# A new order of work on three engines between the gate projections and the matrix-decay heads

### What does this kernel compute?

```python
hl = modulate(rmsnorm(xl, norm1_g), mod_l[0], mod_l[1])
hc = modulate(rmsnorm(xc, norm1_g), mod_c[0], mod_c[1])
fl, fc = mixer_inputs(hl, p, grid_rows), mixer_inputs(hc, p, None)   # u = h @ w_in, then three groups of heads:
# GLA: q, k, v, output gate, log decays from log_sigmoid(low @ w + b)
# RWKV-7 (matrix decay): token shift of u, r, k, v; decays exp(-c * sigmoid(z)); kk = k * rsqrt(sum(k * k)); a, gate
# SSD (state space): xbc = silu(conv(xbc)); dt = softplus(...); y = (C B^T * exp(cum_t - cum_s)) @ (x * dt) + states
(gla_c, gla_l), (rw_c, rw_l), (ssd_c, ssd_l) = token_mixers(fc, fl)  # both directions, context first, then latents
xl = xl + mod_l[2] * mixer_output(fl, gla_l, rw_l, ssd_l, p)         # three norms, gates, concat @ w_out
hl = modulate(rmsnorm(xl, norm2_g), mod_l[3], mod_l[4])
xl = xl + mod_l[5] * moe(hl, p)                                      # top 4 of 32 experts, 1024 -> 2 x 1024 -> 1024
return rmsnorm(xl, final_norm_g)
```

### What was edited?

PE's order is new from GLA level 5 on: the context states of GLA (`gS`) move from level 5 to level 7, `Bt` to level 5, `decay_logits` ahead of most state-space work, `running_sums(q + 2)` ahead of `head_pair(q)`, and so each `head_pair` one slot later. `yp{q}` alternates between groups 4 and 3. The four clamps of a head leave VectorE and become `Relu` activations with `scale=-1` on ScalarE, followed by `Exp` with `scale=-1`; the `dc` group is freed by two reads of ScalarE in place of four of both engines. The first product of the token shifts `rk`, `rr`, `sg` and `rv`, and the copy of `st`, also go from VectorE to ScalarE. The two inverse roots share one `Ln` and one `Exp` phase. The orders of DVE and ACT follow PE's. The diff, cut to its core; what is left out inside the PE part moves unchanged into the helpers `head_sums` (`cc`), `sums_as_rows` (`cs`), `gla_out` (`go`), `gla_states` (`gS`) and `head_states` (`st`), and the bodies of `score_masks`, `weights`, `gather_heads` and `decay_bias` on DVE are unchanged too:

```diff
...
-    t += [("B", 0, 1), ("C", 1, 1), ("ada1", 4, 1), ("mt1", 4, 1), ("xs0", 0, 1), ("xs1", 1, 1), ("gS", 3, 1), ("z0", 0, 1), ("z1", 1, 1)]
+    t += [("B", 0, 1), ("C", 1, 1), ("ada1", 4, 1), ("mt1", 4, 1), ("xs0", 0, 1), ("xs1", 1, 1)]
...
-    t += [("Bt", 3, 1), ("sc", 0, 1), ("rk", 1, 1), ("cc", 3, 1), ("cs", 3, 1), ("ada2", 4, 1), ("mt2", 4, 1), ("go", 3, 1), ("xst0", 2, 1), ("rr", 0, 1),
-          ("gn", 3, 1), ("xst1", 2, 1), ("sg", 1, 1)]
-    t += [("st", 1, 1), ("rv", 0, 1), ("rkn", 3, 1), ("rz0", 1, 1), ("rz1", 1, 1), ("ra", 1, 1), ("rg", 1, 1), ("rvt", 0, 1), ("cr", 1, 1)]
+    t += [("z0", 0, 1), ("z1", 1, 1), ("Bt", 3, 1), ("gS", 3, 1), ("rk", 1, 1), ("sc", 0, 1), ("cc", 3, 1), ("xst0", 2, 1), ("go", 3, 1), ("xst1", 2, 1)]
+    t += [("ada2", 4, 1), ("mt2", 4, 1), ("rz0", 1, 1), ("cs", 3, 1), ("rz1", 1, 1), ("rr", 0, 1), ("gn", 3, 1), ("st", 1, 1), ("sg", 1, 1), ("rkn", 1, 1)]
+    t += [("rv", 0, 1), ("ra", 1, 1), ("rg", 1, 1), ("cr", 1, 1), ("rvt", 0, 1)]
     for q in range(4):
-        t += [(f"dc{q}", 2, 4), (f"yp{q}", 3, 1)]
+        t += [(f"dc{q}", 2, 2), (f"yp{q}", 4 - q % 2, 1)]
...
             level_exp(7)
-            gate_silu(0)
             conv_end("xs0")
-            conv_end("xs1")
-            gate_silu(1)
...
+            gate_silu(0)
+            gate_silu(1)
+            def shift_start(name, c, *dsts):
+                R.arrived(act, name)
+                for j, (dst, m, n) in enumerate(dsts):
+                    act.activation(dst[0:m, :], pair(name)[0:m, 512 * j:512 * j + n], ACT.Copy, scale=muc[0:m, c + j:c + j + 1]).then_inc(shift_init, 1)
             def head_exponents(q):
...
                     h, dc = 2 * q + hh, pair(f"dc{q}")[:, 512 * hh:512 * hh + 512]
                     act.activation(WD[:, h % 4, F_OFF], dc[:, 128:256], ACT.Exp, bias=cumc[:, 2, h:h + 1])
                     act.activation(WD[:, h % 4, B_OFF], dc[:, 256:384], ACT.Exp, bias=cumc[:, 3, 8 + h:9 + h])
+                    e = WD[:, h % 4, F_2:F_OFF]
+                    for i, (u, d) in enumerate(((2, 0), (3, 0), (2, 1), (3, 1))):
+                        ins = act.activation(e[:, i], dc[:, P * i:P * i + P], ACT.Relu, scale=-1.0, bias=sums_at[:, u, 8 * d + h:8 * d + h + 1])
+                    step(ins)
                     R.drained(f"dc{q}", act.activation(CI[:, h % 4], dc, ACT.Exp))
-                for hh in range(2):
-                    h = 2 * q + hh
-                    R.partly(act, f"dc{q}", 3 + hh)
-                    act.activation(WD[:, h % 4, F_2:F_OFF], WD[:, h % 4, F_2:F_OFF], ACT.Exp).then_inc(E_ready, 1)
+                    settle()
+                    act.activation(e, e, ACT.Exp, scale=-1.0).then_inc(E_ready, 1)
+            R.arrived(act, "cc")
+            act.activation(wct.rearrange("p a b -> p (a b)"), pair("cc")[:, 0:32], ACT.Exp).then_inc(ctx_w, 1)
+            shift_start("rk", 2, (kT[:, 0, :], P, NT), (kT[:, 1, :], P, NT))
+            R.arrived(act, "xst0")
+            R.drained("xst0", act.copy(xtk.rearrange("p a b -> p (a b)"), pair("xst0")))
+            R.arrived(act, "cs")
+            R.drained("cs", act.copy(sum_rows[0:64].rearrange("p a b -> p (a b)"), pair("cs", 512)[0:64]))
+            R.emptied(act, "cc")
             head_exponents(0)
-            head_exponents(1)
-            R.emptied(act, "sg")
-            act.activation(sgT[0:64, :], sgT[0:64, :], ACT.Sigmoid).then_inc(gate_sig, 1)
             R.emptied(act, "rz1")
             act.activation(lw, lw, ACT.Sigmoid).then_inc(rz_sig, 1)
+            R.arrived(act, "st")
+            R.drained("st", act.copy(Sst, pair("st").rearrange("p (a b) -> p a b", a=2)))
+            head_exponents(1)
+            shift_start("rr", 0, (rT[:, 0, :], P, L), (rT[:, 1, :], P, L))
+            shift_start("sg", 7, (sgT, 64, L))
+            head_exponents(2)
+            R.emptied(act, "gn")
+            step(act.activation(gsq, gsq, ACT.Ln))
+            R.emptied(act, "rkn")
+            step(act.activation(ktmp[0], ktmp[0], ACT.Ln))
+            settle()
+            act.activation(gsq, gsq, ACT.Exp, scale=-0.5).then_inc(gn_std, 1)
+            act.activation(ktmp[0], ktmp[0], ACT.Exp, scale=-0.5).then_inc(kk_norm, 1)
+            head_exponents(3)
             R.arrived(act, "ra")
             for c in range(2):
                 ins = act.activation(ba[:, c, :], pair("ra")[:, 512 * c:512 * c + 512], ACT.Sigmoid,
...
                 if c == 0:
                     step(ins)
             R.drained("ra", ins)
-            R.emptied(act, "rkn")
-            inverse_root(ktmp[1], ktmp[1]).then_inc(kk_norm, 1)
-            head_exponents(2)
+            R.emptied(act, "sg")
+            act.activation(sgT[0:64, :], sgT[0:64, :], ACT.Sigmoid).then_inc(gate_sig, 1)
+            shift_start("rv", 4, (vT[:, 0, :], P, NT), (vT[:, 1, :], P, NT))
+            R.arrived(act, "rg")
+            R.drained("rg", act.copy(rgt.rearrange("p a b -> p (a b)"), pair("rg", 512)))
             R.arrived(act, "rvt")
             R.drained("rvt", act.copy(Vt.rearrange("p a b -> p (a b)"), pair("rvt")))
-            head_exponents(3)
...
                 for j, (dst, m, n) in enumerate(dsts):
                     src = pair(name)[0:m, 512 * j:512 * j + n]
-                    run(dve.tensor_scalar(dst[0:m, :], src, muc[0:m, c + j:c + j + 1], None, ALU.mult))
+                    if name == "ll":
+                        run(dve.tensor_scalar(dst[0:m, :], src, muc[0:m, c + j:c + j + 1], None, ALU.mult))
+                    else:
+                        dve.wait_ge(shift_init, shifts_at[name] + len(dsts))
                     add_neighbours(dst[0:m, :], src, n, [(-1, B(c + j)[0:m, :]), (1, B(8 + c + j)[0:m, :])], name, j == len(dsts) - 1)
...
             convolve(3, "xs1")
             level_out(dve, 5)
-            R.arrived(dve, "gS")
-            R.drained("gS", dve.tensor_tensor(gSt, pair("gS", 512).rearrange("p (a b) -> p a b", a=2),
-                                              Cb(C_GBLK, 2).unsqueeze(1).to_broadcast([P, 2, 256]), ALU.mult))
             level_keys(6)
             level_out(dve, 6)
             level_keys(7)
             level_out(dve, 7)
-            R.arrived(dve, "sc")
-            sc = pair("sc").rearrange("p (g s t) -> p g s t", g=2, s=2)
...
-            R.drained("sc", ins)
+            R.arrived(dve, "gS")
+            R.drained("gS", dve.tensor_tensor(gSt, pair("gS", 512).rearrange("p (a b) -> p a b", a=2),
+                                              Cb(C_GBLK, 2).unsqueeze(1).to_broadcast([P, 2, 256]), ALU.mult))
             modulation_row(2)
-            level_out(dve, 8)
             R.arrived(dve, "cc")
             dve.wait_ge(ctx_w, 1)
+            step(dve.tensor_copy(sums_at.rearrange("p a b -> p (a b)"), pair("cc", 64)))
             R.drained("cc", dve.tensor_scalar(cumc.rearrange("p a b -> p (a b)"), pair("cc", 64), -1.0, None, ALU.mult))
...
+            level_out(dve, 8)
+            step(dve.tensor_tensor(wct, wct, dtk[:, 0:2, :], ALU.mult))
+            score_masks()
+            shift("rk", 2, (kT[:, 0, :], P, NT), (kT[:, 1, :], P, NT))
             R.arrived(dve, "go")
             R.drained("go", dve.tensor_copy(gO.rearrange("p a b -> p (a b)"), pair("go", 512)))
-            R.emptied(dve, "go")
-            dve.tensor_tensor(gsq, gO, gO, ALU.mult).then_inc(gsq_ready, 1)
-            modulation(2)
-            step(dve.scalar_tensor_tensor(out=A2, in0=mod[:, 32:40, 0], scalar=1.0, in1=pc[:, 72:80], op0=ALU.add, op1=ALU.mult))
-            shift("rk", 2, (kT[:, 0, :], P, NT), (kT[:, 1, :], P, NT))
-            R.arrived(dve, "gn")
-            R.drained("gn", dve.tensor_scalar(gsq.rearrange("p a b -> p (a b)"), pair("gn", 512), 1.0 / 64, EPS, ALU.mult, ALU.add))
-            R.emptied(dve, "xst0")
...
-                    ins.then_inc(xw_ready, 1)
             R.arrived(dve, "xst1")
...
             R.drained("xst1", ins)
+            decay_bias(0)
+            R.emptied(dve, "go")
+            dve.tensor_tensor(gsq, gO, gO, ALU.mult).then_inc(gsq_ready, 1)
+            modulation(2)
+            step(dve.scalar_tensor_tensor(out=A2, in0=mod[:, 32:40, 0], scalar=1.0, in1=pc[:, 72:80], op0=ALU.add, op1=ALU.mult))
+            R.emptied(dve, "xst0")
+            settle()
...
+                    ins.then_inc(xw_ready, 1)
+            decay_bias(1)
+            R.emptied(dve, "rk")
+            for c in range(2):
+                step(dve.tensor_scalar(kk[:, c, :], kT[:, c, :], B(18 + c), None, ALU.mult))
+            dve.wait_ge(conv_silu, 4)
+            weights(0)
+            settle()
+            dve.tensor_tensor(ktmp[0], kk, kk, ALU.mult).then_inc(kk_sq, 1)
+            R.arrived(dve, "gn")
+            R.drained("gn", dve.tensor_scalar(gsq.rearrange("p a b -> p (a b)"), pair("gn", 512), 1.0 / 64, EPS, ALU.mult, ALU.add))
+            shift("rr", 0, (rT[:, 0, :], P, L), (rT[:, 1, :], P, L))
+            shift("sg", 7, (sgT, 64, L))
+            R.arrived(dve, "rkn")
```

(239 more changed lines are left out.)

115 lines of the change are left out of this document (30 added, 85 removed).

### What does the profiler show before the change?

How to read it: one execution, slowest core, us unless ns; L and a number is a source line. 1 busy time by engine, 2 the same in 40 slices (tenths; PEclk the granted TensorE clock), 3 DMA queues, 4 the chain that set the end, 5 groups by cost and what they waited for, 6 DMA issues and landing times.

```text
span 1406.2 us, 21227 instructions
## 1 busy us (share of the span) xinstructions
PE 1285.0 (91%) x9058; PEld 592.5 (42%) x9058; DVE 377.8 (27%) x905; ACT 252.8 (18%) x560; POOL 33.5 (2%) x72
## 2 busy tenths in 40 slices
PE   5999998768879999999999999999999999999997
PEld 3455555347767633333333333333333333333333
DVE  1314426474533312111211121112111211121112
ACT  2322102434332311010101010101010111011001
POOL 0020000001200000000000000000000000000000
PEclk9999999779999999999999999999999999999999
DMA  9653510021035699999999999999999999999994
GB/s 387 281 206 116 213 68 1 10 108 66 3 123 209 257 423 427 428 427 427 426 428 429 427 428 428 429 428 427 429 428 427 427 428 425 429 426 427 427 427 179
DMA packets 33481, 453.95 MB, mean 323 GB/s; under 512 B 3744, under 2 KB 4000, under 8 KB 4352
## 3 DMA queue, kind: packets, MB, share of 16 engines
q1 hardware_dynamic: 33408, 452.86, 76.8%
HBM read 451.79 MB, written 1.05 MB: 322 GB/s over the span
## 4 chain that ended last, share of the span: by engine, by line
PE 78%; DVE 9%; DMA 9%; issue 2%; ACT 1%; DVEq 0%; SPq 0%
PE PS L1830 75%; DMA arena<-in_moe_w_gu 8%; PE PS L2618 1%; DVE arena L1724 1%; DVE arena L1235 1%; DMA arena<-in_ada_first 1%; DVE arena L1730 1%; DVE arena L1727 1%; PE PS L2609 1%; DMA arena<-in_ada_rest 1%; DVE arena L1723 1%; DVE arena L1401 0%; PE PS L2268 0%; DVE arena L1507 0%; DVE arena L1495 0%
## 5 line engine op out<-in xcount | busy, mean ns | idle before, releaser
L1830 PE MATMUL PS<-arena 128*64 128x512 f32 (+12 forms) x8738 | 1245.1, 427 | 74.5 <-issue 15.0
L1830 PEld LDWEIGHTS PS<-arena 128*64 128x64 f32 (+6 forms) x8738 | 560.2, 150 | 710.1 <-issue 626.1
L1723 DVE TENSOR_SCALAR arena<-PS 128x256 f32<-128x256 f32 x64 | 38.6, 603 | 512.0 <-PE PS L1830 512.0
L1081 ACT ACTIVATE arena<-arena 128x256 f32<-128x256 f32 x64 | 26.7, 417 | 486.1 <-DVE arena L1723 486.1
L1752 DVE TENSOR_TENSOR arena<-PS,arena 128x512 f32<-128x512 f32 x32 | 22.2, 692 | 214.1 <-PE PS L1830 214.1
L1091 ACT COPY arena<-PS 128x256 f32<-128x256 f32 x32 | 11.9, 373 | 275.4 <-PE PS L2609 275.4
L2618 PE MATMUL PS<-arena 128*128 128x128 f32 x128 | 26.3, 287 | 32.3 <-DVE arena L1730 32.2
L1072 ACT ACTIVATE arena<-PS,arena 128x128 f32<-128x128 f32 x128 | 48.1, 456 | 35.5 <-PE PS L1830 35.5
L2618 PEld LDWEIGHTS PS<-arena 128*128 128x128 f32 x128 | 14.4, 142 | 58.8 <-DVE arena L1730 42.7
L1724 DVE TENSOR_SCALAR arena<-PS 128x256 f32<-128x256 f32 x64 | 39.1, 610 | 0.0
L1507 DVE COPY arena<-PS 128x384 f32<-128x384 f32 (+2 forms) x48 | 23.1, 488 | 57.9 <-PE PS L1830 57.6
(11 more groups left out here) (245 smaller groups left out, 356.2 us busy)
## 6 DMA issues: line engine op xcount, KB each, us to landing
arena<-in_moe_w_gu SPq DMA_DIRECT2D x128, 2048.0 KB, 25.8
arena<-in_moe_w_down SPq DMA_DIRECT2D x64, 2048.0 KB, 27.2
arena<-in_ada_rest SPq DMA_DIRECT2D x16, 1024.0 KB, 6.7
arena<-in_w_in SPq DMA_DIRECT2D x5, 2048.0 KB, 8.5
arena<-in_ada_first SPq DMA_DIRECT2D x4, 2048.0 KB, 19.0
arena<-in_w_out SPq DMA_DIRECT2D x4, 1024.0 KB, 6.0
arena<-in_tokens SPq DMA_DIRECT2D x1, 2048.0 KB, 8.0
arena<-in_w_in SPq DMA_DIRECT2D x1, 1536.0 KB, 10.8
```

Of the source, the lines that this page charges most:

```text
L1081: act.activation(sgm[:, 256 * half:256 * half + 256], glu[:, 256 * half:256 * half + 256], ACT.Sigmoid, scale=ALPHA).then_inc(sig_ready, 1)
L1723: dve.tensor_scalar(by_rest(glu), of_half(0), LIMIT, None, ALU.min).then_inc(glu_ready, 1)
L1830: ins = pe.matmul(out, lhsT, rhs, start=start, stop=stop, skip_group_check=skip)
```

### How fast was the old version?

| | us |
|---|---|
| median of 3 runs | 1400.68 (1400.44 to 1407.96) |
| the profiled execution: its own time / its span | 1408.04 / 1406.2 |
| PE busy in the span | 1285.0 (91%) |
| DVE busy | 377.8 (27%) |
| ACT busy | 252.8 (18%) |
| mean granted TensorE clock | 0.977 |

### Faster or slower?

New time over old: 0.9893, so faster.

| | before | after |
|---|---|---|
| median of the runs taken together, us | 1404.32 (1400.44 to 1408.1) | 1389.34 (1386.13 to 1392.26) |
| ratio, 95% interval | | 0.9893 (0.9848 to 0.9938) |
| profiled execution: its own time / span, us | 1408.04 / 1406.2 | 1392.26 / 1390.5 |
| first matmul of the matrix-decay heads, us into the span | 315.59 | 299.06 |

The kernel is faster by 1404.32 - 1389.34 = 15.0 us. Both profiled executions are at the slow end of their runs, and they differ by 1408.04 - 1392.26 = 15.8 us. First the waits of PE from 180 to 320 us in the kernel after: releaser, total us, times, longest.

The account below looks back on a forecast made before the run. TensorE's gaps in a hand-to-hand chain with VectorE were taken as the cost; 12 us of waits plus 7.4 us of clock, together 19 us, gave 1382 us, range 1368 to 1397 us.

Parts of the forecast that it names:

- The chain of waits: About 190 to 317 us into the span, TensorE and VectorE work in a chain; three TensorE waits, 16.0 us together, cost.
- Of the 16.0 us of waits I count 12 as removed, the rest as coming back behind ScalarE: TensorE's waits for the `rkn` read (8.8 us), clamps (3.8) and the `xst1` read (3.4): 12 us of 16.0 gained.
- The clamps off VectorE: Between 190 and 317 us, moving the clamps to ScalarE relieves VectorE of 2.29 us for eight, 9.2 us for all.
- the later outputs: Sums of pair q + 2 before the output of pair q give TensorE other work while exponents are made; no separate size.
- mostly hidden: ScalarE's 32 added activations, up to 12 us, mostly hidden as it is busy only 5.08 and 6.03 us in 20.
- The clock, 7.4 us: In two 20 us stretches at clock 0.74 and 0.66, TensorE's busy time falls 7.4 us at full clock, if gaps go.
- All of it passes to the end: The experts after the stretch start earlier by the whole 19 us, since their first loads wait for the mixer's semaphores.

### Why was the prediction right, and where it missed?

**Outcome.** The kernel was forecast at 1382 us, 19 us faster, in a range of 1368 to 1397 us. It took 1389.34 us, 15.0 us less than the kernel before in the same set. Of the 7.3 us by which it lies above the forecast, 3.6 us are the starting point: the kernel before had a median of 1400.68 us in the three runs that the forecast started from, and 1404.32 us in the set of the comparison. The main cause is the new order of the work, with the bank groups that go with it, and not its move from VectorE to ScalarE: with the clamps, the first products of the token shifts and the copy of `st` back on VectorE, and the order and the bank groups new, the kernel took 1388.37 us, a ratio of 0.9885 against 0.9893 for the whole change.

**The chain of waits (right).** The forecast said that TensorE's gaps, 16.0 us in three waits on VectorE, were the cost. All three went. The largest, 8.8 us, arose because the first output needed the weights of pair 0 and the bank group of `rkn`, and VectorE did both only behind the clamps of pair 1, whose sums TensorE computed just ahead of that output. With only those two (and the read of the first decay logits behind them) taken ahead of the clamps of pair 1 in the old kernel, that wait vanished, TensorE's idle time fell from 28.2 to 19.4 us, and the time by 0.49% (0.9951, interval 0.9929 to 0.9972). The Trainium skill, "PSUM — Partial Sum Buffer", section "Engine vs sequencer instructions", calls the queues of ScalarE and VectorE strict FIFO; the traces here agree, as the read of `rkn` ended at 244 us in place of 258 us by its place in the queue alone.

**"Of the 16.0 us of waits I count 12 as removed, the rest as coming back behind ScalarE" (mis-sized).** Not 4 but 13.1 us came back behind ScalarE: 8.2 us ahead of `rg`, since the sigmoids of `ra` and `sg` queue behind the exponents of pair 3, and 4.9 us ahead of the sums of pair 3. Behind both stands TensorE's own order: the buffer of the exponents holds four heads, so ScalarE can start pair 3 only when the output of pair 1 is done, and it stood idle for 9.91 us until then. Of the three large waits together only 16.0 - 13.1 = 2.9 us went. That idle time still fell by 9.2 us (12 were forecast) is due to smaller waits which the forecast did not count and which went as well, such as 2.0 us behind weights (line 1410), 1.3 us behind the read of the decay logits (line 1421), and half of the 4.2 us behind token shifts (line 1235). So the number came closer than the reasoning behind it. With both sigmoids ahead of pair 3 the 8.2 us became 4.9 us one result later, for `cr`, whose bank group waits for the copy of `rg` in the same queue; the time was 1388.61 us, a ratio of 0.9864, which is not told apart from the whole change (0.9893).

**The clamps off VectorE and the later outputs (wrong as causes).** The forecast gave the relief of VectorE, 9.2 us, as part of the mechanism, and the sums of pair q + 2 ahead of output q as what keeps TensorE busy. With the clamps back on VectorE the kernel took 1386.16 us (ratio 0.9873), no slower. The four activations that replace them take 1.14 us a head in series with the exponentials. The forecast expected this cost to be mostly hidden, and it is not: the stretch to the matrix-decay heads is 119.1 us with them and 112.8 us without, in one trace each. With the sums of pair 2 made just ahead of the output of pair 1 again, and those of pair 3 right behind it, the kernel took 1393.8 us (ratio 0.9925, interval 0.9892 to 0.9957), about a third of the gain lost, but within the intervals, and with a stretch no longer than that of the change (118.0 against 119.1 us).

**The clock, 7.4 us (right in size, in part by luck).** The forecast took the busy time of two windows of 20 us back to full clock. Busy time in the stretch did fall by 7.3 us as the clock rose from 0.82 to 0.89, but full clock did not come: in the windows that answer to those two it was 0.83 and 0.80. And the trace before holds 6.8 us at the lower level, 3.4 us of busy time, in a place outside the two windows where TensorE had no gap. Both traces of the old order of TensorE and three of the six of the new one have such a dip there; the trace of the change has none. Without it the busy time would have fallen by some 3.9 us, an estimate from these figures.

**All of it passes to the end (right).** From the first matrix-decay matmul to the end of the span the two traces need 1090.6 and 1091.4 us.

**What stays open.** The one reordering on VectorE brings TensorE's idle time to that of the whole change (19.4 against 19.0 us), but only 0.49% of the 1.07% in time, or 11.5 of the 16.5 us of the stretch by the traces. What the change has beyond it is busy time, 104.66 against 100.04 us, at a clock of 0.85 against 0.89; some 1.7 us of that is a dip of the clock at 195 us, where TensorE has no gap, which one trace has and the other lacks. Which parts of the order give this was not isolated: the candidates are the work put between the sums of pair 1 and the first output, and the sums starting at 214 us in place of 224 us. Nor was the new order of TensorE tried with the old bank groups.

### What carries over to other kernels?

When one engine waits for another, look at what stands ahead of the awaited operation in the other's queue, not at how busy that engine is: VectorE was busy 69 of 136 us, and relieving it of 13 us brought nothing, while a read and a pair's weights a few places earlier gave almost half of the gain. Do not put the producer's input step (the sums of the next pair) directly ahead of a consumer whose operands are made behind it. Before moving the operation that releases a wait, list every condition of the waiting instruction, its bank group too; the trace names only the last. Here the sigmoid of `sg` moved ahead alone left the wait at 8.1 of 8.2 us, since the sigmoid of `ra`, 0.3 us earlier, held the bank group.

### What did the runs show of the hardware?

TensorE's clock also fell where the engine was busy without a gap. In windows of 1 us of the kernel before:

```profile
193.00:194.00 1.00, 1.00 (x11) 1.00 (x10) 0.35 (x1) 0.00 (x0) 0.00 (x0) 0.98 0.00 0
194.00:195.00 1.00, 1.00 (x7) 1.00 (x6) 0.00 (x0) 0.00 (x0) 0.00 (x0) 0.50 0.00 0
...
199.00:200.00 1.00, 1.00 (x2) 0.37 (x2) 0.00 (x0) 0.00 (x0) 0.00 (x0) 0.50 0.00 0
200.00:201.00 1.00, 1.00 (x2) 0.34 (x1) 0.00 (x0) 0.00 (x0) 0.00 (x0) 0.60 0.00 0
```

By the profile PE is busy for every microsecond from 180 us on, and the granted clock is at its lower level, 0.50 or 1.2 GHz, from 194 to about 200.8 us. The kernel after has a clock of 1.00 over 195 to 200 us, and so have the ones with the clamps back and with the outputs in their old slots; those with all work back on VectorE and with sigmoids moved on ScalarE (two runs) show 0.66 there, though TensorE's order up to that point is that of the kernel after, and so does the old kernel with its one reordering on VectorE. By 5 x (1 - 0.66) and 6.8 x 0.5 such a dip costs 1.7 to 3.4 us. Five of the eight traces of this case have it, and traces with one and the same order of TensorE have it or lack it; both with the old order have it.

The clock is also low at a second place, past the stretch, from within a gap of 2.4 us of TensorE on. From 458 to 470 us, in the kernel after, with the sums of pairs 2 and 3 in their old places, and with both sigmoids ahead of the exponents of pair 3:

```profile
458.00:470.00 12.00, 9.61 (x63) 7.88 (x63) 6.43 (x25) 8.30 (x16) 0.00 (x0) 0.86 0.45 190
458.00:470.00 12.00, 9.97 (x44) 8.64 (x46) 4.89 (x17) 5.90 (x12) 0.00 (x0) 0.57 0.29 122
458.00:470.00 12.00, 10.92 (x48) 8.92 (x50) 4.04 (x13) 5.53 (x12) 0.00 (x0) 0.57 0.22 94
```

With the clamps back the clock was 1.00 from 450 to 470 us, across the same gap. By 12 x (0.86 - 0.57) the second and third lost some 3.5 us more than the first, an estimate. The medians of the kernels with the new order lie between 1386.16 and 1393.8 us, and such dips may make up a good part of that; no run tells how much.

A switch from `Exp` to `Sigmoid` on ScalarE costs a table load of 1.28 us (ahead of line 956 at 275.42 us), inside the wait of 8.2 us; from `Exp` to `Relu` and back there is none (the first head of pair 2, 249.30 to 251.95 us). The Trainium skill, "ScalarE: Activation LUTs", section "What ACT_TABLE_LOAD costs", gives about 1283 ns for the load and about 1380 ns of drain with it, 2.66 us in all. The trace agrees on the load. Of the drain it shows nothing here: the last `Exp` ends at 275.41 us and the first `Sigmoid` starts at 276.72 us, 1.31 us later.
